# Expert blocks: three weight sets instead of two, both guessed experts ahead of the gather of all rows

## The diff under test

The block list leaves out a second block of the first guess: that expert gets 128 slots in one piece. The rows of both guessed experts are gathered first, with 192 columns, and both experts are worked off while the gather of all rows is spread between their parts. A third set of weights is put in memory that other stages have left (`more`, `xh`, `late`, and a part of the constants), and the first listed expert is loaded into it as soon as the list is known. The loop takes three blocks in a round, after one block ahead of it; its count is `max(2, number of 3k + 2 <= end)`. Hence the program has 2 + 1 + 3 x rounds sets of weights to load, where it had 1 + 2 x rounds.

The core of the diff (`...` marks what is left out):

```diff
...
         pe.wait_ge(self.oh_ready, 1)
         for t in range(T):
-            last = nc.tensor.matmul(k.bank[:, 7, 0:64], k.c("ones"), k.oh[:, 2, t, :], start=t == 0, stop=t == 1)
-        nc.tensor.matmul(k.bank[:, 6, 0:128], k.c("lt"), k.oh[:, 2, :, :], start=True, stop=False, skip_group_check=True)
-        last = nc.tensor.matmul(k.bank[:, 6, 64:128], k.c("ones"), k.oh[:, 2, 0, :], start=False, stop=True, skip_group_check=True)
-        last.then_inc(self.rank_ready, 1)
-        pe.wait_ge(self.list_ready, 1)
-        nc.tensor.transpose(k.bank[0:1, 4, P:2 * P], k.small[:, 0:1], k.c("ident")).then_inc(self.row_ready, 1)
-        self.experts.clear(pe)
-        self.experts.gather(pe)
+            last = nc.tensor.matmul(k.bank[:, 5, P:P + 64], k.c("ones"), k.oh[:, 2, t, :], start=t == 0, stop=t == 1)
+        nc.tensor.matmul(k.bank[:, 5, 0:128], k.c("lt"), k.oh[:, 2, :, :], start=True, stop=False, skip_group_check=True)
+        last = nc.tensor.matmul(k.bank[:, 5, 64:128], k.c("ones"), k.oh[:, 2, 0, :], start=False, stop=True, skip_group_check=True)
+        last.then_inc(self.row_ready, 1)
+        pe.wait_ge(self.norm.xn_ready, 2)
+        pe.wait_ge(experts.sel_ready, 1)
+        for c in range(KC):
+            if c == 5:
+                pe.wait_ge(experts.xs_taken, 3)
+                pe.wait_ge(self.list_ready, 1)
+                nc.tensor.transpose(k.bank[0:1, 6, S:S + P], k.small[:, 0:1], k.c("ident")).then_inc(self.row_ready, 1)
+            experts.gather_early(pe, c)
+        experts.front(pe)
+    def turn_offsets(self, pe):
...
+        placed = wk[:, 800:928].rearrange("p (t n) -> p t n", t=T)
+        chain(v.scalar_tensor_tensor(placed, rank, 1.0, k.oh[:, 2, :, :], ALU.add, ALU.mult))
+        for oh, key in ((second, cols(24, 2)), (first_oh, cols(26, 2))):
+            tt(scr, placed, every(oh), ALU.mult)
+            chain(v.tensor_reduce(key, scr, AX, ALU.add))
+        self.experts.select_early(chain, cols(24, 2), cols(26, 2))
         nb, end, big = wk[:, 600:664], wk[:, 664:728], wk[:, 728:792]
-        zero = wk[:, 928:992]
+        zero, tmp = wk[:, 928:992], wk[:, 200:264]
         chain.mark(v.memset(zero, 0.0))
-        guess = self.experts.guess
-        both, second = guess.at(guess.BOTH, 64), guess.at(guess.SECOND, 64)
+        chain.mark(v.scalar_tensor_tensor(tmp, cnt, SLOTS + 0.5, not_first, ALU.is_gt, ALU.mult))
         chain(v.scalar_tensor_tensor(nb, cnt, 0.5, guess.at(guess.NEITHER, 64), ALU.is_gt, ALU.mult))
-        for n in range(1, S // SLOTS):
+        tt(nb, nb, tmp, ALU.add)
+        for n in range(2, S // SLOTS):
             chain(v.scalar_tensor_tensor(nb, cnt, n * SLOTS + 0.5, nb, ALU.is_gt, ALU.add))
         chain(v.tensor_tensor_scan(end, nb, zero, 0.0, ALU.add, ALU.add))
         chain(v.tensor_scalar(big, end, k.c("row"), None, ALU.is_le))
         chain(v.tensor_reduce(cols(1, 1), big, AX, ALU.add))
         chain(v.tensor_scalar(cols(0, 1), cols(1, 1), float(NEXP - 1), None, ALU.min), self.list_ready)
-        chain(v.tensor_copy(k.rounds[0:1, 0:1], end[0:1, NEXP - 1:NEXP]))
-        chain(v.tensor_single_scalar(k.rounds[0:1, 1:2], k.rounds[0:1, 0:1], 1, ALU.logical_shift_right))
-        chain(v.tensor_single_scalar(k.rounds[0:1, 2:3], k.rounds[0:1, 1:2], 1, ALU.add))
-        dve.wait_ge(self.row_ready, 1)
-        chain(v.tensor_copy(k.eid[0:1, :], k.bank[0:1, 4, P:2 * P]), self.eid_ready)
-        def every(row):
-            return row.rearrange("p (t n) -> p t n", t=1).to_broadcast([P, T, NEXP])
-        rank = k.bank[:, 6, 0:128].rearrange("p (t n) -> p t n", t=T)
-        slots = wk[:, 800:928].rearrange("p (t n) -> p t n", t=T)
+        thirds = wk[0:1, 320:352]
+        chain(v.tensor_scalar(thirds, guess.row(guess.STEPS, 32)[0:1, :], end[0:1, NEXP - 1:NEXP], None, ALU.is_le))
+        chain(v.tensor_reduce(cols(28, 1)[0:1, :], thirds, AX, ALU.add))
+        chain.mark(v.tensor_scalar(k.rounds[0:1, 0:1], cols(28, 1)[0:1, :], 2.0, None, ALU.max))
...
+    SETS = 3
+    AHEAD = 2
+    FRONT = 6
+    NARROW, WIDE_ONE = SLOTS, 2 * SLOTS
+    EARLY = NARROW + WIDE_ONE
...
+    def landing(self, b, n):
+        k = self.k
+        if b == 2:
+            return ((k.more_loaded, 0), (k.xh_loaded, 0), (k.late_loaded, 0))[n]
+        if b == 0 and n < 2:
+            return ((k.ext_loaded, 32), (self.half_loaded, 0))[n]
+        n = (self.u0 + self.RING[3 * b + n]) % NSLOT
+        return k.w_loaded[n], (self.u0 - n + NSLOT - 1) // NSLOT * UNIT_INC
...
+    def half(self, b, m):
+        if b == 2:
+            a = CONST["mask_lt"][0]
+            return (self.k.late[:, :], self.k.con[:, a:a + SLOT // 2])[m]
+        return self.piece(b, 2)[:, m * SLOT // 2:(m + 1) * SLOT // 2]
...
-        for n, w in enumerate((gate, up, down)):
-            if not guessed:
-                sp.wait_ge(self.k.w_used, self.freed(i, h, n + 1))
-            elif self.SLOT[3 * h + n] <= NSLOT:
-                sp.wait_ge(self.k.w_used, self.u0 + 1 + self.SLOT[3 * h + n] % NSLOT)
-            to = self.piece(h, n)
-            sp.dma_start(to if n < 2 else to.rearrange("p (m n) -> p m n", m=2), w).then_inc(self.landing(self.SLOT[3 * h + n])[0], 16)
...
     def sp(self, sp):
         k = self.k
+        def expert(j):
+            return sp.value_load(k.eid[0:1, j], min_val=0, max_val=NEXP - 1)
         sp.wait_ge(self.guess.ready, 1)
-        for h in (1, 0):
-            self.load(sp, sp.value_load(k.gid[0:1, 1 - h:2 - h], min_val=0, max_val=NEXP - 1), None, h, guessed=True)
+        e = sp.value_load(k.gid[0:1, 1:2], min_val=0, max_val=NEXP - 1)
+        self.load(sp, e, 0, 0)
+        sp.wait_ge(k.w_used, self.u0 + 1)
+        self.load(sp, e, 0, 1)
+        self.load(sp, e, 0, 2)
+        e = sp.value_load(k.gid[0:1, 0:1], min_val=0, max_val=NEXP - 1)
+        for n in range(3):
+            sp.wait_ge(k.w_used, self.u0 + 2 + n)
+            self.load(sp, e, 1, n)
         sp.wait_ge(self.route.eid_ready, 1)
-        self.load(sp, sp.value_load(k.eid[0:1, 0:1], min_val=0, max_val=NEXP - 1), None, 1)
+        e = expert(slice(0, 1))
+        for n in range(3):
+            self.load(sp, e, 2, n)
+        d, e = expert(slice(1, 2)), expert(slice(2, 3))
+        for block, b, n, free in ((d, 0, 0, 1), (d, 0, 1, 2), (e, 1, 0, 3), (e, 1, 1, 4), (d, 0, 2, 5), (e, 1, 2, 6)):
+            sp.wait_ge(k.w_used, self.done(free))
+            self.load(sp, block, b, n)
+        e = expert(slice(3, 4))
+        for n in range(3):
+            sp.wait_ge(k.w_used, self.freed(None, 2, n + 1))
+            self.load(sp, e, 2, n)
         with sp.Fori(0, self.rounds(sp, 1)) as i:
-            for h in range(2):
-                self.load(sp, sp.value_load(k.eid[0:1, bass.ds(i * 2 + (1 + h), 1)], min_val=0, max_val=NEXP - 1), i, h)
-    def clear(self, pe):
-        k, nc = self.k, self.k.nc
-        pe.wait_ge(self.route.norm.xn_ready, 2)
...
+    def gather_early(self, pe, c):
+        k, nc = self.k, self.k.nc
+        if c == KC - 1:
+            pe.wait_ge(self.xs_taken, 4)
+        for t in range(T):
+            last = nc.tensor.matmul(self.early_bank(c), k.xn[:, t, c * P:(c + 1) * P],
+                                    self.w(self.SE + t * self.EARLY, self.EARLY), start=t == 0, stop=t == 1)
+        last.then_inc(self.xs_made, 1)
+    def gather(self, pe, c):
+        k, nc = self.k, self.k.nc
+        if c == 0:
+            pe.wait_ge(self.sel_ready, 2)
+            pe.wait_ge(self.y_taken, 1)
+        elif c >= 2:
+            pe.wait_ge(self.xs_taken, KC + c - 1)
+        for t in range(T):
+            last = nc.tensor.matmul(k.bank[:, (4, 7)[c % 2], :], k.xn[:, t, c * P:(c + 1) * P], self.w(self.G + t * 512, 512),
+                                    start=t == 0, stop=t == 1)
+        last.then_inc(self.xs_made, 1)
...
+    def front(self, pe):
+        k, nc = self.k, self.k.nc
+        ident, x = k.c("ident"), self.early()
+        hid, ht = self.w(self.HI, 256), self.w(self.HT, 256)
+        def narrow(n, bank):
+            self.arrived(pe, None, 0, n)
+            for c in range(KC):
+                if n == 0:
+                    pe.wait_ge(self.xs_taken, c + 1)
+                for m in range(2):
+                    last = nc.tensor.matmul(k.bank[m * SLOTS:(m + 1) * SLOTS, bank, 0:256], x[:, c, 0:self.NARROW],
+                                            self.piece(0, n)[:, c * 512 + m * 256:c * 512 + (m + 1) * 256],
+                                            start=c == 0, stop=c == KC - 1)
+            last.then_inc(k.w_used, 1)
+        def wide(n, bank):
+            self.arrived(pe, None, 1, n)
+            for c in range(KC):
+                last = nc.tensor.matmul(k.bank[:, bank, :], x[:, c, self.NARROW:], self.piece(1, n)[:, c * 512:(c + 1) * 512],
+                                        start=c == 0, stop=c == KC - 1)
+            last.then_inc(k.w_used, 1)
+        narrow(0, self.GATE)
+        narrow(1, self.UP)
+        self.route.turn_offsets(pe)
```

(206 more changed lines are left out.)

182 lines of the change are left out of this document (111 added, 71 removed).

## What the kernel has to compute

```python
D_MODEL, SEQ = 1024, 256
MOE_EXPERTS, MOE_TOP_K, MOE_HIDDEN, MOE_BLOCK = 64, 2, 512, 128

def hierarchical_moe(h, w_gr, b_gr, w_er, b_er, w_gate, w_up, w_down):
    ...                        # g_sel: the best of 8 groups for each token
    top_v, top_i = lax.top_k(e_sel_logits, MOE_TOP_K)        # two experts in that group
    weights = g_gate[:, None] * jax.nn.softmax(top_v, axis=-1)
    eid = g_sel[:, None].astype(jnp.int32) * MOE_EXPERTS_PER_GROUP + top_i.astype(jnp.int32)
    ...                        # the 512 assignments are sorted by expert and cut into blocks
    def expert_block(args):
        xblk, e = args
        hid = jax.nn.silu(xblk @ w_gate[e]) * (xblk @ w_up[e])
        return hid @ w_down[e]
    yb = lax.map(expert_block, (xb, blk_expert)).reshape(n_buf, d)
    out = jnp.zeros((n_tok, d), jnp.float32).at[buf_tok].add(yb.astype(jnp.float32) * buf_w[:, None])
    return out.astype(h.dtype).reshape(b, s, d)
```

## Baseline

| | us |
|---|---|
| time, median of 3 runs (2835.4 to 2838.53) | 2837.35 |
| span of the profiled execution | 2834.4 |
| TensorE busy | 2708.1 (96%) |
| TensorE weight loads busy | 2280.6 (80%) |
| VectorE busy | 1438.2 (51%) |
| ScalarE busy | 515.2 (18%) |

### Its profile

The page is one execution under the profiler, slowest core; times in us unless marked ns, Lnnn a source line. Parts: engine busy times, 40 slices in busy tenths (PEclk is TensorE's granted clock), DMA queues, the critical chain, the costliest instruction groups (busy, mean ns, idle before and its releaser), DMA issues. The chain is left out here.

```text
span 2834.4 us, 44443 instructions
## 1 busy us (share of the span) xinstructions
PE 2708.1 (96%) x18750; PEld 2280.6 (80%) x18750; DVE 1438.2 (51%) x2805; ACT 515.2 (18%) x1095; POOL 0.2 (0%) x4
## 2 busy tenths in 40 slices
PE   8999899999999999999999999999998898888887
PEld 8998799999988999888988998888896554444443
DVE  7768677687555775544345657365434111111112
ACT  1001410010043100223010012344302111111111
POOL 0000000000000000000000000000000000000000
PEclk9999999999999999999999999899999999999999
DMA  7644145355354453536544444555554899999997
GB/s 232 212 157 156 52 157 179 134 182 176 120 134 149 151 177 116 135 108 156 170 149 149 155 121 107 150 150 133 137 171 182 339 427 426 426 426 426 427 427 332
DMA packets 371212, 589.09 MB, mean 208 GB/s; under 512 B 17104, under 2 KB 328688, under 8 KB 348912
## 3 DMA queue, kind: packets, MB, share of 16 engines
q1 hardware_dynamic: 366256, 582.21, 58.4%
q10 hardware_dynamic: 4800, 4.63, 0.6%
HBM read 585.72 MB, written 1.08 MB: 207 GB/s over the span
## 5 line engine op out<-in xcount | busy, mean ns | idle before, releaser
L844 PE MATMUL bank<-hR,ring 128*128 128x128 f32 x2112 | 267.4, 277 | 3.9 <-DVE hR L426 3.9
L3498 DVE TENSOR_TENSOR wk<-bank,wk 128x256 f32<-128x256 f32 x43 | 26.1, 608 | 466.5 <-PE bank L3421 466.5
L844 PEld LDWEIGHTS bank<-hR,ring 128*128 128x128 f32 x2112 | 252.7, 194 | 4.9 <-DMA ring<-in_ffn_w_in 2.7
L3441 PE MATMUL bank<-ring,wk 128*64 128x512 f32 x688 | 157.1, 598 | 24.1 <-ACT wk L3458 24.1
L3421 PE MATMUL bank<-ring,wk 128*64 128x256 f32 x1344 | 153.0, 381 | 19.6 <-DMA ring<-in_w_expert_up 19.6
L3421 PEld LDWEIGHTS bank<-ring,wk 128*64 128x64 f32 x1344 | 94.3, 137 | 85.3 <-DMA ring<-in_w_expert_up 26.8
L1164 PE MATMUL bank<-big,ring 128*128 128x128 f32 x1320 | 159.6, 275 | 0.0
L1164 PEld LDWEIGHTS bank<-big,ring 128*128 128x128 f32 x1320 | 153.5, 192 | 0.1
L733 PE MATMUL bank<-hR,ring 128*128 128x256 f32 x704 | 152.3, 379 | 0.0
L733 PEld LDWEIGHTS bank<-hR,ring 128*128 128x128 f32 x704 | 133.8, 190 | 18.2
L2272 PE MATMUL bank<-big,ring 128*128 128x256 f32 x640 | 141.2, 379 | 1.5 <-ACT big L2844 1.0
(11 more groups left out here) (495 smaller groups left out, 4619.3 us busy)
## 6 DMA issues: line engine op xcount, KB each, us to landing
ring<-in_ffn_w_in SPq DMA_DIRECT2D x88, 1024.0 KB
ring<-in_w_expert_down SPq DMA_DIRECT2D x43, 2048.0 KB
ring<-in_w_in SPq DMA_DIRECT2D x96, 512.0 KB
ext<-in_w_expert_gate SPq DMA_DIRECT2D x22, 2048.0 KB, 25.6
big<-in_w_expert_up SPq DMA_DIRECT2D x22, 2048.0 KB, 25.8
ring<-in_w_expert_gate SPq DMA_DIRECT2D x21, 2048.0 KB
ring<-in_w_expert_up SPq DMA_DIRECT2D x21, 2048.0 KB
ring<-in_ffn_w_out SPq DMA_DIRECT2D x40, 1024.0 KB
```

Source lines behind the costliest of these rows:

```text
L844: last = nc.tensor.matmul(k.bank[:, 2 * (n % 4) + p // 4, (p % 4) * P:(p % 4 + 1) * P], a[:, c, m * P:(m + 1) * P], b[:, c, :], start=c == ...
L3441: last = nc.tensor.matmul(k.bank[m * SLOTS:(m + 1) * SLOTS, self.DOWN, :], ht[:, c * SLOTS:(c + 1) * SLOTS], self.piece(h, 2)[:, a:a + 512 ...
L3498: chain(v.tensor_tensor(by_row, up, gate, ALU.mult), self.hid_ready)
```

## On the chip

New time over old: 1.0076, so slower.

The changed kernel takes 2858.31 us (median of 4 runs, 2857.15 to 2859.91), the kernel before 2837.16 us beside it. The ratio is 1.0076, 95% interval 1.0064 to 1.0088: slower by 21 us.

What follows compares the result with a forecast made beforehand. The prediction took weight transfer, 14.76 us a set, to bound the expert loop; one set fewer (14.8 us) and better overlap (3 us) make 18 us, so 2837.35 - 18 gives 2819 us, range 2809 to 2829.

Steps and rivals of the forecast that it cites:

- The step that failed: Expert loop's block list: first guess has over 64 rows, its extra block leaves the list, 13 rounds and 42 sets.
- The rival: Expert loop: list of 41, first guess at most 64 rows, 14 rounds load 45 sets, 2863 us; slower, chance 0.11.
- two cases: Expert loop: 13 rounds with 42 sets at 2819 us, or 14 rounds with 45 sets at 2863 us.
- the better overlap: Start of the expert loads: gains only 3 of the 18 us, besides 14.8 for one set.
- The moment of 2250 us: First listed block's gate, which the next load needs: about 65 us of TensorE work from 2180, ending near 2250.
- The prediction's own way: Expert loads after that gate: from 2250, 37 sets of 14.76 us end at 2796.5 instead of 2814.6.
- 23 us of lead: First listed load goes at about 2186 instead of 2209.39; not all the lead survives, buffers full after three sets.

## Looking back

### Why the prediction was wrong

**The main cause: 45 sets of weights instead of 43.** Moving 6 MB of weights for a block sets the pace of the experts at 14.73 to 14.76 us a set. The kernel before with one round added (45 sets) took 2867.79 instead of 2837.48 us. The changed kernel with a round taken away (42 sets, its last block with rows left out) took 2815.48 us. With two blocks ahead of its loop instead of one, so that 43 sets are enough, and its other parts as they were, it took 2828.23 us, which is 9.2 us faster than the kernel before. So the measured 21 us are some 30 us for two more sets, less some 9 us that the new organisation brings.

**The step that failed.** The prediction set out correctly that 43 sets mean a list of 40 or 41 blocks. It then took as likely that the first guessed expert has over 64 rows, so that its extra block leaves the list and 13 rounds are enough. No row of the profile showed that; 512 rows on 64 experts are 8 on average. A run whose loop did one round more for each of the limits 16, 24 and 64 that the rows of the first guess exceed loaded 48 sets instead of 45, one round more: the first guess has 17 to 24 rows. By the reference it is expert 54 with 20. The guess is drawn from the tokens before the third block has added to them, and it misses expert 35, the only one with over 64 rows (111). The list stays at 41 blocks. The new loop with its block ahead takes 1 + 3 x rounds blocks, 40 or 43, so it needs 14 rounds and loads weights for two empty places; the old one, with 1 + 2 x 21 = 43 sets in all, had none. The count of rounds alone shows the list: 40 blocks or fewer would have made 13 rounds, and the old kernel's 21 rounds allow 41 at most. The list being 41 before and after, the change took no block off it.

**The rival had it.** The prediction named this very case as the strongest way to a slower kernel, 45 sets and 2863 us; it came at 2858.3. What was wrong was its chance, 0.11, and a range (2809 to 2829) that held only one of two cases between which the profile could not tell. The two cases lie 44 us apart, and each was foreseen to within 5 us (2819 against 2815.5, 2863 against 2858.3).

**What the better overlap is worth.** The prediction gave it about 3 us, which was too little. At an equal number of sets it is 9.2 us (43 sets) and 9.5 us (45 sets) by the medians, 8.4 and 6.8 us by the profiled spans. For the spans the rows account. With 43 sets in both, the last loads of the old kernel end near 2209.39 + 41 x 14.76 = 2814.55 us, those of the changed one near 2246.31 + 38 x 14.73 = 2806.05 us: 8.5 us. The prediction's own way, 38 sets of 14.76 us from 2250, gives 3.7; the other 4.8 are a start of the queue 3.7 us earlier and a pace 0.03 us shorter, 1.1 us over 38 sets. With 45 sets in both, the same sum from the starts in the two traces (2209.98 and 2249.27 us) gives 6.2 of the 6.8 us. The medians show more than the spans because the profiled executions are not the median ones: those of the old kernel, with 43 and with 45 sets, were the fastest of the four measured with them, and that of the changed kernel with 45 sets was the slowest of its four.

**The moment of 2250 us was met by luck.** The prediction summed TensorE's work from 2180 us on to 65 us, which is 2245, and put the end of the first listed block's `gate` near 2250. In the trace that work ended at 2241.4 us, 61.3 us after its start at 2180.1. Then came a wait of 2.3 us for ScalarE, and a `gate` of 5.4 us instead of 3.7, for the granted clock fell to 0.50 in it. That made 2249.3; where the clock stayed at 1.00, it was 2246.3. Neither the wait nor the clock stood in the sum.

**Why 23 us of lead brought so little.** This part held. The first listed expert is loaded 23 us earlier, but three sets fill all the memory that is free, and the queue waits from about 2233 to 2249 us for TensorE, which has the work of both guesses and the gather of all rows before it frees a slot. With this load held back by 15.4 us, the time rose by only 1.8 us. When TensorE's work before that point was cut (64 instead of 128 slots, the sums of the guesses moved behind `gate` and `up`), the next load went out at 2231.5 instead of 2246.3 us and the kernel fell from 2828.23 to 2815.85 us; there, holding the first load back by 12.0 us cost 5.2 us.

**The 128 slots** cost on both counts. They removed no block, and `gate` of that guess took 7.03 us on TensorE instead of 3.67, inside the stretch that keeps the queue waiting. With 64 slots (and 43 sets in both) the kernel took 2818.77 instead of 2828.23 us.

### What to carry to other kernels

When a loop is unrolled further and its count comes from the data, write down the number of passes that each possible count gives before anything else: here a place without rows costs as much as one with rows, about 15 us, and one block of difference in the list was worth three of them. A case that hangs on data which the profile doesn't show is looked up where it can be: here running the reference on its inputs gives the rows of every expert, without the chip. Where it can't be, the range must span both outcomes. Starting the first transfer earlier is worth only what no later hole takes back; look where the buffers run out next, and shorten the work that frees the next one.

### What the runs showed that I had not expected

One matrix of an expert block costs TensorE about half as much with 64 slots as with 128, although both stream 4096 columns (3.67 and 7.03 us). So widening a block to spare a load is not free for TensorE, even where the weights are the same. And a transfer's time to landing (40.4 us against 25.8) says nothing of the rate, which was 427 and 426 GB/s: it grew because three sets in place of two stand in the queue.
